# Queries, keys and memory queries with tokens on partitions, head sums on VectorE, and separate banks for the last two output tiles

## The diff under test

Queries, keys and memory queries of the second block are projected with the activations as weights, so that tokens come out on partitions. VectorE sums the squares of each head along the free axis (`head_sums`); keys are multiplied by their factors as rows; TensorE then turns queries, keys and memory queries (`turn_rows`, eight transposes each), and ScalarE copies them out of PSUM (`turned`). The sums by matmul and the spreading of the key factors are gone. The wait for the final norm (`x3_ready`) moves from slot 8 to the first MoBA scores. In the last down unit, tiles 6 and 7 go to banks 3 and 2, the earlier partial sum of both is added to x ahead, and each of the two tiles is added and stored by itself.

```diff
+            def unit_rows(first, u):
+                return proj[:, first + u:first + u + 3:2, :]
+            def turned(first, n, **kw):
+                act.wait_ge(sem("qk_spread"), n)
+                for i in range(2):
+                    copy(proj[:, first + 2 * i:first + 2 * i + 2, :], pair(ps[:, ROWS_BANK + i, :]), **kw)\
+                        .then_inc(sem("qk_ready"), 1)
...
-                        empty(w, proj[:, 2 * k:2 * k + 2, :], pair(bank))
+                        empty(w, unit_rows(Q2 if kind == "q" else K2, k % 2), pair(bank))
...
                 if s == 5:
                     root("qk", tokens=eps_mix)
+                    turned(Q2, 1)
...
+                if s == 8:
+                    turned(K2, 2, scale=gmoba)
                 if s == 9:
                     root("qm", tokens=eps_mix)
+                if s == 10:
+                    turned(QM, 3)
...
+            def head_sums(name, squares, u, width, last):
+                dve.wait_ge(sem(f"{name}_sq"), u + 1)
...
+                for tt in range(NT):
+                    for c in range(2):
+                        ins = V.tensor_reduce(to[:, tt, c], squares[:, 2 * u + tt, P * c:P * c + P]
+                                              .rearrange("p (h k) -> p h k", k=width), AX_X, ALU.add)
...
+                if 2 <= s < 6:
+                    head_sums("qk", tmp, s - 2, HD, s == 5)
                 if s == 5:
                     invert("qk", NT)
                     dve.wait_ge(sem("qk_rstd"), 1)
+                    dve.wait_ge(emptied["act"], EVACUATED[WIN2 + 3][1])
                     k = STAT["qk"][0] + 16
-                    V.tensor_copy(probs[:, :, 0:512]...
+                    for tt in range(NT):
...
+                        ins = V.tensor_tensor(rows, rows, each.unsqueeze(3).to_broadcast([P, 4, 2, HD]), ALU.mult)
+                    ins.then_inc(sem("qk_rstd"), 1)
...
                 if s == 6:
-                    for i in range(2):
-                        r = spread("qk", i)
-                        c = slice(K2 + 2 * i, K2 + 2 * i + 2)
-                        V.scalar_tensor_tensor(out=proj[:, c, :], in0=proj[:, c, :], scalar=gmoba, in1=r,
-                                               op0=ALU.mult, op1=ALU.mult).then_inc(sem("qk_ready"), 1)
...
+                if s in (8, 9):
+                    head_sums("qm", conv_t, s - 8, P, s == 9)
...
+            dve.wait_ge(gemm_done, FF[1] + 3 * FJ - 1)
+            link(V.tensor_tensor(x[:, 6:8, :], x[:, 6:8, :], pair(ps[:, 7, :]), ALU.add))
...
+            dve.wait_ge(sem("bank_summed1"), 4)
+            V.tensor_tensor(x[:, 6, :], x[:, 6, :], ps[:, LAST_BANKS[0], 0:S], ALU.add).then_inc(sem("x6_ready"), 1)
+            dve.wait_ge(gemm_done, FF[1] + 3 * FJ)
+            V.tensor_tensor(x[:, 7, :], x[:, 7, :], ps[:, LAST_BANKS[1], 0:S], ALU.add).then_inc(sem("x6_ready"), 1)
...
+            def turn_rows(first):
+                for c in range(4):
+                    for tt in range(NT):
+                        at = S * (c % 2) + P * tt
+                        ins = nc.tensor.transpose(ps[:, ROWS_BANK + c // 2, at:at + P],
+                                                  proj[:, first + 2 * tt + c // 2, P * (c % 2):P * (c % 2) + P], ident[:, :])
+                ins.then_inc(sem("qk_spread"), 1)
...
                 if kind == "moba" and i == 0:
-                    pe.wait_ge(sem("qk_ready"), 2)
+                    pe.wait_ge(sem("qk_ready"), 6)
+                    pe.wait_ge(sem("x3_ready"), 1)
...
                 if w == WIN2 + 4:
                     pe.wait_ge(sem("kmem_ready"), 2)
-                    statistics("qk", tmp, (sem("qk_sq"), 0), range(0, 4))
+                    pe.wait_ge(emptied["act"], EVACUATED[WIN2 + 1][1])
+                    turn_rows(Q2)
+                if w == WIN2 + 7:
...
+                    turn_rows(K2)
+                if w == WIN2 + 9:
...
+                    turn_rows(QM)
...
-                if s == 4:
-                    statistics("qk", tmp, (sem("qk_sq"), 0), range(4, 8))
                 if s == 5:
-                    broadcast("qk", first=4)
                     broadcast("mix")
                     broadcast("final")
-                if s == 8:
-                    pe.wait_ge(sem("x3_ready"), 1)
-                    statistics("qm", conv_t, (sem("qm_sq"), 0))
```

More of the change, by code:

```diff
@@ L118 @@
 TURN_BANK = 4
+ROWS_BANK = 4
 START_STEPS = ([(0, kt) for kt in range(3)] + [(1, kt) for kt in range(3)] + [(0, 3), (1, 3)]
@@ L123 @@
 NORMS = {"mem": (KT, 0, 3, 3), "one": (KT, 0, 6, 6), "two": (KT, 0, 4, 4), "final": (KT, 0, 3, 6), "mix": (KT, 0, 3, 3),
-         "ffn2": (KT, 0, 3, 3), "memk": (4, 1, 3, 4), "diff": (4, 1, 4, 4), "qk": (8, 2, 4, 4), "qm": (4, 1, 6, None)}
+         "ffn2": (KT, 0, 3, 3), "memk": (4, 1, 3, 4), "diff": (4, 1, 4, 4), "qk": (8, 2, 4, 4), "qm": (4, 1, 3, None)}
 STAT, N_STAT = {}, 0
@@ L131 @@
 LAST_TILE_BANK = 3
+LAST_BANKS = (3, 2)
 WIDE = S + 2
@@ L395, in _ @@
                     load(r, ffn_source(f, *FFN_TAIL[c - 3 * FJ]))
-            for u in range(4):
+            for u in range(3):
                 sp.wait_ge(sem("x6_ready"), u + 1)
                 sp.dma_start(out[u], x[:, 2 * u:2 * u + 2, :].rearrange("p a b -> p (a b)")).then_inc(sem("stored"), 16)
-            sp.wait_ge(sem("stored"), 16 * 4)
+            for a in range(2):
+                sp.wait_ge(sem("x6_ready"), 4 + a)
+                sp.dma_start(out[3][:, S * a:S * a + S], x[:, 6 + a, :]).then_inc(sem("stored"), 16)
+            sp.wait_ge(sem("stored"), 16 * 5)
         @block.gpsimd
@@ L502, in root @@
                     return
-                mean = memk_saved if name == "memk" else ps[:, bank, 0:n]
+                mean = memk_saved if name == "memk" else std[:, c:c + n]
+                channels_of = {"memk": 1.0, "qk": 1.0 / HD, "qm": 1.0 / P}[name]
                 def of(columns, tt):
@@ L509, in root @@
                 for tt in range(NT):
-                    copy(of(std[:, c:c + n], tt), of(mean, tt), ACT.Sqrt, bias=tokens[:, tt:tt + 1])\
+                    copy(of(std[:, c:c + n], tt), of(mean, tt), ACT.Sqrt, bias=tokens[:, tt:tt + 1], scale=channels_of)\
                         .then_inc(sem(f"{name}_std"), 1)
+            def unit_rows(first, u):
[5 more added lines that the diff above has]
+                        .then_inc(sem("qk_ready"), 1)
             def scaled_tile(name, c, gain):
@@ L863, in _ @@
                         copy(conv_t[:, c:c + 2, :], pair(bank), ACT.Square).then_inc(sem("qm_sq"), 1)
-                        empty(w, proj[:, QM + c:QM + c + 2, :], pair(bank))
+                        empty(w, unit_rows(QM, k - 6), pair(bank))
                     elif kind == "cc":
@@ L987, in invert @@
                 V.reciprocal(rstd[:, c:c + n], std[:, c:c + n]).then_inc(sem(f"{name}_rstd"), 1)
+            def head_sums(name, squares, u, width, last):
+                dve.wait_ge(sem(f"{name}_sq"), u + 1)
+                heads = P // width
+                n = 2 * NT * heads
+                at = STAT[name][0] + n * u
+                to = std[:, at:at + n].rearrange("p (c t h) -> p t c h", t=NT, h=heads)
+                for tt in range(NT):
+                    for c in range(2):
+                        ins = V.tensor_reduce(to[:, tt, c], squares[:, 2 * u + tt, P * c:P * c + P]
+                                              .rearrange("p (h k) -> p h k", k=width), AX_X, ALU.add)
+                if last:
+                    ins.then_inc(sem(f"{name}_mean"), 1)
             def spread(name, i=0):
@@ L1495, in _ @@
                     dve.wait_ge(sem("qk_rstd"), 1)
+                    dve.wait_ge(emptied["act"], EVACUATED[WIN2 + 3][1])
                     k = STAT["qk"][0] + 16
-                    V.tensor_copy(probs[:, :, 0:512].rearrange("p a (b c) -> p a b c", c=HD),
-                                  rstd[:, k:k + 16].rearrange("p (a b) -> p a b", a=2).unsqueeze(3).to_broadcast([P, 2, 8, HD]))\
-                        .then_inc(sem("qk_rstd"), 1)
+                    for tt in range(NT):
+                        rows = proj[:, K2 + 2 * tt:K2 + 2 * tt + 2, :].rearrange("p a (b h k) -> p (a b) h k", b=2, h=2)
+                        each = rstd[:, k:k + 16].rearrange("p (c t h) -> p t c h", t=NT, h=2)[:, tt]
+                        ins = V.tensor_tensor(rows, rows, each.unsqueeze(3).to_broadcast([P, 4, 2, HD]), ALU.mult)
+                    ins.then_inc(sem("qk_rstd"), 1)
                 if s == 7:
@@ L1658, in both_channels, with both_positions, statistics @@
                 ins.then_inc(gemm_done, 1)
-            def statistics(name, src, ready=None, part=None):
+            def both_positions(w, ready, h):
+                b = unit_banks(w)[0]
+                for kt in range(KT):
+                    pe.wait_ge(ready[0], ready[1] + (kt // ready[2]) + 1)
+                    for i in range(2):
```

(42 more changed lines are left out.)

## What the kernel has to compute

```python
h = rmsnorm(x, g_mix)
proj = h @ w_in
(c_b, c_c, c_x, q, k, v, q_m, g1, g2, g3) = jnp.split(proj, cuts, axis=-1)
...
qh = rmsnorm(q.reshape(bsz, s, 8, 64), moba_q_gain)      # per head of 64 channels
kh = rmsnorm(k.reshape(bsz, s, 8, 64), moba_k_gain)
y_moba = moba_attention(qh, kh, vh)                      # one block of 256: causal attention
...
q = rmsnorm(q_m.reshape(bsz, s, 4, 128), memq_gain)      # memory queries, heads of 128 channels
...
x = x + (jax.nn.silu(a) * b) @ w_down                    # the end of the second block
```

## The kernel as it stood

| what | value |
|---|---|
| median of three runs | 829.13 us |
| the profiled execution's own time | 827.34 us |
| its span in the trace | 825.5 us |
| TensorE (PE) busy | 812.5 us, 98% |
| VectorE (DVE) busy | 622.1 us, 75% |
| ScalarE (ACT) busy | 434.3 us, 53% |
| chain that ended last, TensorE's share | 89% |
| granted TensorE clock, mean | 0.998 |

### Profiler output for the unedited kernel

The page is one execution under the profiler, slowest core; times in us unless marked ns, Lnnn a source line. Parts: engine busy times, 40 slices in busy tenths (PEclk is TensorE's granted clock), DMA queues, the critical chain, the costliest instruction groups (busy, mean ns, idle before and its releaser), DMA issues.

```text
span 825.5 us, 14878 instructions
## 1 busy us (share of the span) xinstructions
PE 812.5 (98%) x6272; PEld 779.2 (94%) x6272; DVE 622.1 (75%) x891; ACT 434.3 (53%) x581; POOL 33.3 (4%) x32
## 2 busy tenths in 40 slices
PE   7899999999999999999999999999999999999998
PEld 7899999999999999999999999999999999999997
DVE  5998998897889986776956486643787776777764
ACT  7838667637555444444845455655336534435341
POOL 1000000000000000000000000000000121111210
PEclk9999999999999999999999999999999999999999
DMA  9997858874647875554543535345435655455501
GB/s 355 424 422 248 299 179 311 314 268 154 211 146 254 308 256 200 170 192 153 191 168 109 199 117 183 117 153 175 177 121 186 220 205 188 160 203 198 179 27 51
DMA packets 25345, 169.02 MB, mean 205 GB/s; under 512 B 2880, under 2 KB 3136, under 8 KB 5696
## 3 DMA queue, kind: packets, MB, share of 16 engines
q1 hardware_dynamic: 25136, 168.08, 56.3%
q10 hardware_dynamic: 144, 0.01, 0.0%
HBM read 167.03 MB, written 1.05 MB: 204 GB/s over the span
## 4 chain that ended last, share of the span: by engine, by line
PE 89%; DVE 4%; DMA 3%; ACT 1%; issue 1%; SPq 1%; DVEq 0%
PE ps L1583 60%; PE ps L1614 14%; PE ps L1616 7%; PE ps L1655 3%; DMA side_x<-in_w_ada 2%; DMA raw<-in_w_in 1%; PE ps L1818 1%; PE ps L1847 1%; DVE wlo L955 1%; PE ps L1798 1%; PE ps L1682 1%; PE ps L1799 1%; ACT whi L457 1%; DVE side_x L931 1%; DVE xn L931 1%
## 5 line engine op out<-in xcount | busy, mean ns | idle before, releaser
L955 DVE TENSOR_TENSOR wlo<-raw,whi 128x2048 fp32r<-128x2048 f32 (+1 forms) x130 | 291.4, 2248 | 102.6 <-ACT whi L457 98.4
L457 ACT ACTIVATE whi<-raw 128x2048 fp32r<-128x2048 f32 (+2 forms) x139 | 250.6, 1810 | 104.4 <-PE ps L1616 69.8
L1583 PE MATMUL ps<-h_two,whi 128*128 128x256 f32 x1328 | 245.2, 286 | 2.2 <-DVE wlo L955 2.1
L1583 PEld LDWEIGHTS ps<-h_two,whi 128*128 128x128 f32 x1328 | 208.1, 193 | 4.4 <-DVE wlo L955 2.3
L1583 PE MATMUL ps<-h_two,wlo 128*128 128x256 f32 x664 | 188.5, 284 | 0.0
L1583 PEld LDWEIGHTS ps<-h_two,wlo 128*128 128x128 f32 x664 | 127.9, 193 | 0.0
L1583 PE MATMUL ps<-flo,whi 128*128 128x256 f32 x352 | 99.6, 283 | 0.0
L1583 PE MATMUL ps<-fhi,whi 128*128 128x256 f32 x352 | 99.6, 283 | 0.0
L1583 PE MATMUL ps<-fhi,wlo 128*128 128x256 f32 x352 | 99.6, 283 | 0.0
L1614 PE MATMUL ps<-g_two,whi 128*128 128x512 f32 x256 | 90.8, 399 | 0.0
L1614 PE MATMUL ps<-h_two,whi 128*128 128x512 f32 x224 | 79.5, 399 | 0.0
(11 more groups left out here) (249 smaller groups left out, 1438.8 us busy)
## 6 DMA issues: line engine op xcount, KB each, us to landing
raw<-in_w_up SPq DMA_DIRECT2D x44, 1024.0 KB, 4.9
raw<-in_w_in SPq DMA_DIRECT2D x43, 1024.0 KB, 4.9
raw<-in_w_down SPq DMA_DIRECT2D x22, 1024.0 KB, 5.0
raw<-in_w_ada SPq DMA_DIRECT2D x14, 1024.0 KB, 6.3
raw<-in_branches SPq DMA_DIRECT2D x10, 1024.0 KB, 5.5
raw<-in_w_out SPq DMA_DIRECT2D x4, 1024.0 KB, 5.3
raw<-in_w_o SPq DMA_DIRECT2D x4, 1024.0 KB, 4.9
raw<-in_w_mem_kv SPq DMA_DIRECT2D x3, 1024.0 KB, 9.0
```

Of the source, the lines that this page charges most:

```text
L457: return nc.scalar.activation(dst, src, func, **kw)
L955: V.tensor_tensor(wlo[:, w % SPLIT, c:UNIT], raw[:, slot, c:UNIT], f32(whi[:, w % SPLIT, c:UNIT]), ALU.subtract).then_inc(raw_done, 1)
L1583: ins = mm(out_, l, r, start=start and i == 0, stop=stop and i == 2, **kw)
```

## A guess before measuring

TensorE was taken to bound the kernel where the change acts: 7.5 us removed and 2.6 added, net -4.9, plus 0.3 for a wait, minus 0.4 at the end, gives -5.0 us: 824.2 us, range 822.8 to 826.2.

## On the chip

Run time went down by 1.0%.

The change takes 820.39 us (median of 6 runs, 820.10 to 821.94) against 829.0 us before (median of 6, 825.97 to 830.45): ratio 0.990, 95% interval 0.988 to 0.992. The forecast was 824.2 us, in a range of 822.8 to 826.2; the kernel is faster than the range. The profiled execution took 820.29 us, with a span of 818.5 us (before: 827.34 and 825.5).

The account below looks back on a forecast made before the run.

Parts of the forecast that it names:

- the tail: Kernel end: last sum over 256 columns instead of 512, 0.69 to about 0.4 us, last store halved; together 0.4 us less.
- what leaves TensorE: TensorE in the changed part: 7.5 us removed, 2.6 us added for 24 transposes, net 4.9 us less.
- the projections cost the same with swapped operands: Query and key projections on TensorE: still 48 matmuls of 256 columns per unit, operands swapped, no time added.
- VectorE and ScalarE take the new work in idle time: Other engines work in TensorE's shadow; VectorE's new head sums, about 1 us per unit, fall into its idle time.
- the 0.3 us allowed for a wait there: First convolution unit: TensorE and the normalised input both arrive at about 445.7 us; 0.3 us allowed for a new wait.
- The rival: Between slots 5 and 9 the statistics chain delays weight rounding, TensorE waits some 7 us: about 831 us; chance of slower 0.03.
- one for one: TensorE bounds the kernel between 420 and 475 us, so what it stops doing shortens the end by the same amount.
- 5.0 us: Whole kernel: total saving, from -4.9 us TensorE work, +0.3 us new wait and -0.4 us at the end.
- the forecast's work and tail of 5.3 us: The forecast's 4.9 us less on TensorE and 0.4 us less at the end, without the 0.3 us wait allowance.

Follow-up runs that it names:

- the tail alone: Kernel before with only output tiles 6 and 7 in banks 3 and 2, earlier sums added ahead, each tile added and stored by itself: 827.74 us, ratio 0.9999.

## Afterwards

### Why the prediction was right on the work and wrong on the time

**The main cause.** The change removes TensorE work and a wait, and with them a lull: 1.35 us in which TensorE waited for the final-norm scaling, then 1.95 us of sixteen one-column matmuls, the memory-query sums. Behind this lull the granted clock could fall from 1.00 (2.4 GHz) to 0.50 (1.2 GHz) for a few microseconds. In a comparison of 17 runs before and 6 after, at a mean clock of 1.000 the kernel before takes 826.15 us (median of 3 runs) and the changed one 820.13 (median of 5): 6.0 us for the work, the wait and the tail. The medians of all runs of that comparison lie 8.3 us apart (828.45 to 820.17); the other 2.3 us are falls of the clock that the median run of before had and the median run after has not. With the lull alone put back into the changed kernel (the wait and the sixteen one-column matmuls) runs at mean clocks of 0.996 and 0.994 came back, up to 827.62 us. Over all runs with a known clock in the experiments and of the changed kernel, 22 of the 62 with the whole lull have a mean clock of 0.996 or 0.994, and none of the 30 without it or with only one half of it.

Of the 6.0 us the traces show 5.6: 5.1 in TensorE's queue and 0.5 in the tail. The remaining 0.4 us is not located; three traces, one of before and two of after, reach the first of the changed rows at 423.16, 423.42 and 422.88 us, so up to 0.5 us of difference arises ahead of it.

**Right: what leaves TensorE.** The forecast took off 3.4 us for the head sums of queries and keys, 0.9 us for spreading the key factors, and 3.2 us for the memory-query sums with the wait ahead of them, and added 2.6 us for 24 transposes. The traces show 3.36, 0.87, 3.45 and 2.61 us: net 5.1 us where 4.9 were forecast. The 3.2 us are an addition slip, as the two rows it is made of, 1.95 and 1.35, give 3.3.

**Right: the projections cost the same with swapped operands.** The four query and key units in a row hold TensorE from 395.49 to 419.39 us before and, with the operands swapped, from 395.74 to 419.65 us after: 23.9 us in both traces.

**Right: VectorE and ScalarE take the new work in idle time.** A unit's four head reductions took 0.86 us (forecast about 1 us). The normalised input for the first convolution unit was ready at 445.27 us, and TensorE came at 445.73; the 0.3 us allowed for a wait there were not spent, so this term was too high by all of it. The rival, that the new chain of sums, root and turns holds up the weights by some 7 us, did not come: TensorE has no wait between 400 and 500 us after.

**Right, slightly small: the tail.** Forecast 0.4 us; 0.27 us came from the halved last sum and 0.25 us between its end and the end of the span. With the tail alone the lowest run was 0.6 us below the lowest of before.

**Wrong: the step from TensorE's queue to the time.** The forecast took a microsecond removed from TensorE as a microsecond of the end, "one for one", with no term for the clock. The trace of before already held the counterexample: behind the wait and the one-column sums 120 matmuls took 15.99 us instead of 14.4, with the granted clock at 0.50 from about 459 to 462 us. That 1.6 us went with the lull. The sum has the wait at its own 1.35 us only, though the mean clock of that trace was 0.998 and not 1.

**Wrong: the base of the sum.** The forecast took its 5.0 us off 829.13 us, the median of three runs, although the trace that gave the sum was of an execution of 827.34 us with one fall of the clock. The spread between runs is mostly falls: in the set of 17 runs, 825.6 to 831.3 us, the runs of before lie by mean clock in four groups, of 825.6 to 826.4, 827.2 to 828.1, 828.5 to 829.4 and 830.4 to 831.3 us. From the first of them, 826.15 us, the forecast's work and tail of 5.3 us lead to 820.9 us, 0.7 us above what was measured at that clock. The clocks of the three runs behind 829.13 us are not known, but their times (828.87 to 830.45 us) lie in the two slowest of these groups. By the groups, some 3.0 us of the base were falls of the clock (829.13 less 826.15), and these made most of the miss.

**What is not settled.** Neither the idle time without the sums nor the sums without the idle time showed a fall behind the place of the lull, but each in one trace only. The clocks of the timed runs point the same way: none of the 12 with the wait moved away and none of the 6 with the wait but no sums has a mean clock below 0.997; the 12 span 2.0 us, where the runs before span 5.0 us. That it takes both is likely, not shown: six runs are few, and most of these 18 runs still have a smaller loss of clock (0.997 or 0.998 in 12 of them), which a trace placed only twice, near 42 us both times. How often a fall comes also differed between the two sets of runs of before, taken on different chips (0.996 or 0.994 in 5 of 23 runs and in 9 of 17), and was not explained.

### What to carry to other kernels

Price a lull of TensorE with what follows it: read the granted clock by stretches of a few microseconds behind every wait and every run of tiny matmuls, because the busy shares stay at 100% while the clock is halved. Where the runs of a kernel lie in groups, sort them by mean clock before a sum is taken off their median, and take it off the group that the trace belongs to. Sums of one or two columns each are dear on a full TensorE (eight took 1.7 us, as much as 14 matmuls of 256 columns); turned so that the free axis is summed, the same eight cost VectorE 1.7 us (0.86 for four), for which TensorE did not wait here, and TensorE 0.87 us for the turn.

### What the runs showed of the hardware that was not expected

- The same instructions ran at 1.2 GHz in one execution and at 2.4 GHz in another. Behind the same lull the clock was at 0.50 from about 459 to 462 us in one trace and from 456 to 463 us in another, and in a third, with the lull put back into the changed kernel, it stayed at 1.00; near 42 us, behind an idle stretch of 2.1 us that all these kernels have, it fell in two of the seven traces. The section "Part 1: The HAM clock gate (the "warmup" mystery)" of the Trainium skill's page "TensorE: Matmul & The Clock Gate" says that the slow phase at the start of a kernel differs from run to run, as the monitor behind it does not start with the kernel. The falls here come later in the kernel; the traces agree that they differ from run to run too, and why was not tested here.
- One fall cost 1.6 us here, the longer one about twice that: 0.2 to 0.4% of this kernel.
